# Four blocks of a fused two-layer transformer kernel closed with no_gpsimd_drain=True

**Profiler page.** How to read it: one execution, slowest core, us unless ns; L and a number is a source line. 1 busy time by engine, 2 the same in 40 slices (tenths; PEclk the granted TensorE clock), 3 DMA queues, 4 the chain that set the end, 5 groups by cost and what they waited for, 6 DMA issues and landing times. The chain is left out here.

```text
span 2975.7 us, 36781 instructions
## 1 busy us (share of the span) xinstructions
PE 2726.6 (92%) x13602; PEld 2265.4 (76%) x13602; DVE 1493.7 (50%) x2280; ACT 1222.8 (41%) x1954; POOL 581.1 (20%) x483
## 2 busy tenths in 40 slices
PE   7999899988897699999994899689998999999999
PEld 6887767777776588888883787578876888888887
DVE  4770374465503888888884577456614211221121
ACT  4111243665312477777773310566513312222130
POOL 3222212101220122222222221000022322222221
PEclk9999999999997799999997999799999999999999
DMA  4123124203334599999994311000022211111112
GB/s 151 50 88 122 53 75 150 73 26 100 102 113 154 189 371 383 388 378 374 374 369 156 121 49 34 1 1 1 15 100 68 60 50 46 50 45 52 50 50 78
DMA packets 139399, 380.18 MB, mean 128 GB/s; under 512 B 25984, under 2 KB 49280, under 8 KB 114688
## 3 DMA queue, kind: packets, MB, share of 16 engines
q1 hardware_dynamic: 122032, 344.76, 33.1%
q0 software_dynamic: 10656, 20.99, 2.0%
q10 hardware_dynamic: 6576, 12.58, 1.2%
HBM read 346.81 MB, written 49.28 MB: 133 GB/s over the span
## 5 line engine op out<-in xcount | busy, mean ns | idle before, releaser
L412 POOL TENSOR_TENSOR w_lo<-w_raw,w_hi 128x512 fp32r<-128x512 f32 (+2 forms) x312 | 388.6, 1250 | 1560.6 <-ACT w_hi L387 1559.7
L387 ACT ACTIVATE w_hi<-w_raw 128x512 fp32r<-128x512 f32 (+2 forms) x312 | 184.3, 601 | 976.9 <-PE banks L461 949.5
L2153 DVE TENSOR_TENSOR w_lo<-w_raw,w_hi 128x2048 fp32r<-128x2048 f32 x192 | 436.5, 2290 | 66.0 <-ACT w_hi L2089 60.4
L2089 ACT ACTIVATE w_hi<-w_raw 128x2048 fp32r<-128x2048 f32 x187 | 355.8, 1925 | 39.5 <-PE banks L2210 39.5
L461 PE MATMUL banks<-w_hi,act_hi 128*128 128x512 f32 (+1 forms) x768 | 295.8, 385 | 22.9 <-POOL w_lo L412 9.9
L461 PE MATMUL banks<-act_hi,w_hi 128*128 128x512 f32 x768 | 301.2, 392 | 8.3 <-DVE act_lo L266 3.7
L461 PE MATMUL banks<-act_lo,w_hi 128*128 128x512 f32 x768 | 300.1, 391 | 0.0
L461 PE MATMUL banks<-act_hi,w_lo 128*128 128x512 f32 x768 | 300.1, 391 | 0.0
L461 PE MATMUL banks<-w_hi,act_lo 128*128 128x512 f32 (+1 forms) x768 | 294.9, 384 | 0.0
L461 PE MATMUL banks<-w_lo,act_hi 128*128 128x512 f32 (+1 forms) x768 | 294.5, 384 | 0.0
L2208 PE MATMUL banks<-w_hi,xT 128*128 128x512 f32 x512 | 206.1, 402 | 1.4 <-DVE xT L2158 1.4
(11 more groups left out here) (463 smaller groups left out, 5177.0 us busy)
## 6 DMA issues: line engine op xcount, KB each, us to landing
w_raw<-in_w SPq DMA_DIRECT2D x192, 1024.0 KB, 7.6
w_raw<-in_w_in SPq DMA_DIRECT2D x96, 256.0 KB, 2.7
w_raw<-in_w_up SPq DMA_DIRECT2D x72, 256.0 KB, 2.8
w_raw<-in_w_down SPq DMA_DIRECT2D x64, 256.0 KB, 2.7
scratch_gateT<-gate_staged SPq DMA_DIRECT2D x32, 256.0 KB, 2.0
gate<-scratch_gateT SPq DMA_DIRECT2D x32, 256.0 KB, 3.3
w_raw<-in_w_out SPq DMA_DIRECT2D x32, 256.0 KB, 3.1
y_rows<-scratch_y SPq DMA_DIRECT2D x8, 1024.0 KB, 8.9
```

What stands on the lines that cost most here:

```text
L387: act.activation(v.w_hi[:, i % RING, :cols], v.w_raw[:, i % RING, :cols], ACT.Copy).then_inc(hi_done, 1)
L412: pool.tensor_tensor(v.w_lo[:, i % RING, :cols], v.w_raw[:, i % RING, :cols], v.w_hi[:, i % RING, :cols].bitcast(F32), ALU.subtract).then_ ...
L2089: act.activation(hi[c % SLOTS][:, :], raw[c % TILES][:, :], ACT.Copy).then_inc(hi_done, 1)
L2153: dve.tensor_tensor(lo[c % SLOTS][:, :], raw[c % TILES][:, :], hi[c % SLOTS][:, :].bitcast(F32), ALU.subtract).then_inc(lo_done, 1)
```

**Timings so far.**

| what | value |
|---|---|
| time, median of 3 | 2973.67 us |
| the profiled execution's own time | 2977.6 us |
| span of the profiled execution | 2975.7 us |
| busy: PE, DVE, ACT, POOL | 2726.6, 1493.7, 1222.8, 581.1 us |
| first attention, from its first GpSimd instruction to that of the next stage | 337.72 to 486.05 us |
| second attention, to the next stage's first DMA issue | 486.04 to 702.65 us |
| experts, first ScalarE instruction to the next stage's first DMA issue | 994.51 to 1602.02 us |
| last scatter of the experts: start; landing after | 1593.13 us; 3.1 us |
| second projection's first load issue; first TensorE instruction | 1602.02 us; 1625.39 us |
| granted TensorE clock, 1592 to 1602 us and 1602 to 1625 us | 0.63 and 0.50 |

**Task.**

```python
def first_block(x, ...):
    h = rms_norm(x, norm_mix)
    proj = h @ w_in
    hq, hf, hi, hog, dq, dk, dv, gate_hg, gate_da = split(proj)
    o_hg = hgrn2_chunked(...)                       # 4 heads, chunks of 64: attention 1
    y_hg = (rms_norm(o_hg) * silu(hog)) @ w_branch_hg
    o_da = diff_attention(q1, q2, k1, k2, v, lam)   # 4 heads, causal: attention 2
    y_da = rms_norm(o_da) @ w_branch_da
    x = x + (sigmoid(gate_hg) * y_hg + sigmoid(gate_da) * y_da) @ w_out
    xn = rms_norm(x, norm_moe)
    # router: top group of 4, top 2 of its 8 experts, rows packed in blocks of 128
    # experts: hid = silu(xb @ w1[e]) * (xb @ w3[e]); y = hid @ w2[e]
    return x + hier_moe(xn, ...)
def second_block(x, ...):
    proj = rmsnorm(x) @ w_in_2
    ...                                             # two attentions, output, MLP
```

**Patch.** Four blocks get the argument `no_gpsimd_drain=True`, which leaves GpSimd's DRAIN out of the block's closing; the barrier and the drains of the other engines stay. The constants' block, the dense stages and the second block's attention stage keep theirs.

```diff
@@ -814,7 +814,7 @@ hgrn_stage
-    with nc.Block() as block:
+    with nc.Block(no_gpsimd_drain=True) as block:
```

**Effect.** The edit hardly moved the run time (-0.19%).

| | before | after |
|---|---|---|
| time, median | 2973.65 us (2969.58 to 2975.53, 14 runs) | 2967.95 us (2962.49 to 2971.99, 14 runs) |
| ratio, 95% interval | | 0.9981 (0.9973 to 0.9989) |
| span of the profiled execution | 2975.7 us | 2965.9 us |
| busy PE, DVE, ACT, POOL | 2726.6, 1493.7, 1222.8, 581.1 us | 2722.3, 1495.9, 1223.2, 581.8 us |

The kernel gains 5.7 us in the medians, by the interval 3.3 to 8.0 us. The two profiled executions lie 9.8 us apart, more than the medians, and part of what they show is the scatter of single executions.

The account below looks back on a forecast made before the run. The prediction took GpSimd's closing drain at the experts' end as what all engines waited for: 2973.67 less 5.3 us, nothing from the other three blocks, gives 2968.4 us, between 2965.6 and 2971.6.

Parts of the forecast that it names:

- The drain costs only where it ends last; nothing from the other three blocks.: Closings of the four blocks: a drain costs time only where GpSimd's ends last; both attentions and the router should gain nothing.
- The term of 5.3 us, with which the whole next stage moves forward.: Experts' end: the 5.29 us drain should go, and the next stage, hanging on that barrier, should start earlier by it.
- The wait for the landing stays, and the drain behind it goes.: Experts' end: GpSimd's program still waits for the last scatter to land; only the 5.29 us of drain after it should go.
- The rival: the barrier's semaphores wait for the same work, and nothing is gained.: Experts' barrier: its semaphore instructions also wait for GpSimd's queued work, the block closes at 1602.0 us, time 2973.7 us; no separate chance.
- the sum of the prediction: Whole kernel: 2973.67 - 5.3 = 2968.4 us, 0.18% less, with only the experts' drain counted.
- TensorE's clock, whose recovery behind the gap may fall differently, as the source of scatter.: Gap after the experts: TensorE's clock, 0.50 to 0.63 there, may recover differently; with run scatter 2 to 3 us either side.
- The scatter had landed before the drain began.: Experts' end: GpSimd's program waits for the last scatter's landing, so it had landed before the drain began at 1596.5 us.

**Why the prediction was right, and what it left open.**

The change takes GpSimd's DRAIN, an instruction that closes each engine's part of a block ahead of the barrier, out of the closing of four blocks. **The main cause of the gain is the drain at the experts' end.** Once the last scatter (an indirect DMA that GpSimd starts) had landed, it was the only thing that the other engines still waited for: from the start of that scatter to the next stage's first load it took 8.89 us before and 3.57 us after, 5.32 us less, and the kernel became 5.7 us faster (2973.65 to 2967.95 us, ratio 0.9981, 0.9973 to 0.9989).

- *The drain costs only where it ends last; nothing from the other three blocks.* Shown for the closings of the blocks. In the first attention it took 4.86 us but ended at 483.5 us, ahead of ScalarE's at 485.8; in the second attention and the router it ended 110 and 72 us before the block. With those three left out alone the kernel took 2972.8 us against 2973.2, ratio 1.0000 (0.9991 to 1.0009). For the kernel's total it isn't shown to better than 2 us, see below.
- *The term of 5.3 us, with which the whole next stage moves forward.* It measured 5.32 us at the seam, and 3.6 us remained between scatter and load in every profile without a closing or early drain in the experts (four of them). At TensorE's first instruction 4.8 us of it were left. In three of these four profiles some 0.5 to 0.9 us were given back at once: SyncE's issue of the load of the norm's gains took 2.1 us instead of 0.46, and one packet of the instruction queue fell into the same microseconds; in the fourth, without that packet, it took 0.47 us, and no time was lost. The kernels with the fills and with the early drain had the packet and a slow issue too (2.52 us, and 2.13 us for the load behind it), so it doesn't go with the missing drain. From the barrier to TensorE's first instruction it was 23.9 to 24.9 us in the five profiles with the packet and 23.0 to 23.4 in the three without. That the fetch is the cause was not tried.
- *The wait for the landing stays, and the drain behind it goes.* Shown. With 3.6 us of fills put ahead of the drain, it still needed 5.3 us after them, and the distance from scatter to load grew from 8.9 to 12.4 us. With the drain placed by hand right behind the scatter, ahead of the wait, the distance was 7.0 us and the kernel took 2969.7 us. The drain doesn't watch something that runs by itself since the scatter; it takes its 5.3 us from where it begins.
- *The rival: the barrier's semaphores wait for the same work, and nothing is gained.* It fell. The barrier followed GpSimd's last instruction by 0.3 us. The rival was right that the drain stands for work, though, which the sum of the prediction leaves aside: the next drain of GpSimd, at the end of the second projection, was 6.99 us long instead of 1.57, and ended 14 us before VectorE began to drain. The gain is a move of 5.4 us from an exposed place to a hidden one.
- *TensorE's clock, whose recovery behind the gap may fall differently, as the source of scatter.* It was the clock in part, but not there: from TensorE's first instruction behind the gap to the end of the second projection all eight profiled executions took 227.4 to 228.1 us. It fell ahead of the gap instead. The last expert's products ran at a granted clock of 0.51 for some microseconds in the kernel before (0.63 us each) and at 1.00 in the kernel after (0.39 us each); that goes with 2.7 us, and it differed between two profiled executions of one and the same kernel, the one with only the experts' drain left out.
- *The scatter had landed before the drain began.* It had: GpSimd's program waits for the landing, 3.1 us after the scatter's start at 1593.13 us, and the drain began at 1596.5 us. The Trainium skill, in "Perfetto Trace Analysis", section "DMA Instruction — SWDGE (GPSIMD)", says that the record of such a DMA on GpSimd ends when its descriptors are written, not when the data has moved; the trace agrees, with 0.97 us recorded for the last scatter and 3.1 us to its landing. That is why the end of the record alone doesn't say that the data has landed, and the wait in the program has to be looked for.
- *The number.* The forecast of 2968.4 us lies 0.5 us from the measured 2967.95, and that closeness is in part luck. In the seven comparisons that were run, the change of the median differs from that of the distance from scatter to load by between 3.2 us to the slow side (the fills) and 1.5 us to the fast side (the early drain). With the experts' drain alone left out, for which the prediction's sum is the same, the kernel took 2970.0 us.

What stays open is a remainder of 2 us. With the experts' drain alone left out the kernel took 2970.0 us, in two sets of 11 runs on two chips (ratios 0.9992 and 0.9989), while all four gave 2968.0 and 2968.1. The seam accounts for 5.3 us in both kinds, less what was given back at once. Alone, the three other drains brought 0.4 us with an interval of 2.7 us to either side. In the eight profiles no stretch separates the kernels with the three drains from those without, but two lean that way: from TensorE's first instruction behind the gap to the end of the second block's attentions the kernels with them took 525.7 to 527.3 us and those without 522.8 to 526.5, and the clock's fall in the last expert, worth 2.7 us, stands in three of the four executions with them and in none of the four without. So the remainder is either the scatter of runs or a small effect of the code or of the clock; none of them was tried apart.

**What to carry to other kernels.**

Look in the trace at the closing instructions of every block: the engine whose drain ends last is the one that costs, and only by the time since the last other engine had drained or, if that was later, since the drain could begin. Where GpSimd started DMAs in a block and is the last to arrive, its drain can be some 5 us in which all others wait, as here. Where the program already waits for the landing, leave it out, if a later drain has other engines' work to hide behind: here the 5.4 us came back in one that nobody waited for. Or place it earlier: right behind the scatter, where it overlapped the landing, it left 7.0 us from scatter to load instead of 8.9. Count the gain at the seam and not in the spans of two profiles: single executions differed by more (9.8 us here) than the change was worth (5.7 us).

**What the runs showed of the hardware that was not expected.**

- GpSimd's drain after the experts' DMAs took 5.3 to 5.5 us, counted from its beginning or from the end of the operation before it: 5.29 and 5.47 us behind the landing, 5.3 us behind the fills, which ended 3.8 us after the landing, and 5.4 us right behind the scatter, ahead of the landing. In the first attention it took 4.86 us, of which the first 0.9 overlap the record of its last direct DMA. In the router it took 0.23 us, after two scatters whose indices were all out of bounds. After ordinary vector work it took 1.4 us, in which the last operation's own 1.3 us are contained.
- The work is done once and can be put off: over 220 us later, in the second projection, the next drain was 6.8 to 7.0 us long in all four profiles whose experts had none, and 1.57 to 1.58 us in the four that had one, early or late. GpSimd's additions and splits (0.7 to 3.4 us each) had run meanwhile without it.
- Of the first attention's drain little was seen to return: without it, the second attention has none either, and the next one kept, in the branches, took 1.52 us instead of 0.85, in all four profiles of each kind.
